# A hybrid conv/attention block with expert lookup: VectorE's static schedule places block 0's row tiles by an allowance per weight unit

## What was changed

`until` gets an allowance: it grows by 2.6 row tiles for each unit of modelled time that `until` is asked to cover, is cut off at 7 (the ring's slots), and a step of `block_rows` is placed only while it is above zero; `u_row` and `v_row` count what is used. The loops outside `until` do not look at it. In the queries, `choose(1, 0)` now waits in program order for all heads of block 0 to have been chosen, where it waited for all `peer_u` row tiles of block 0 and its gates; for this the head scores `tops` get two buffers, by the parity of the block. `HEAD_STEPS` was not used.

```diff
--- before.py
+++ after.py
@@ -40,7 +40,7 @@
 VP = 4
 DG = 4
 HG = 4
-HEAD_STEPS = 14
+ROWS_PER_UNIT = 2.6
 SLOPES = [float(np.float32(np.power(np.float32(2.0), np.float32(-8.0 * (h + 1) / NQ)))) for h in range(NQ)]
 
 GROUPS = ((0,), (1, 2, 3))
@@ -175,7 +175,7 @@
         pick = sb("pick", [P, 2, TOPK, TOPK])
         cand = sb("cand", [P, TOPK, TOPK])
         cand2 = sb("cand2", [P, TOPK * TOPK])
-        tops = sb("tops", [P, PH, TOPK])
+        tops = sb("tops", [P, 2, PH, TOPK])
         sumv = sb("sumv", [P, TOPK])
         sumi = sb("sumi", [P, TOPK], U32)
         sump = sb("sump", [P, 2, TOPK], U32)
@@ -646,7 +646,7 @@
                 heads.did(v.max(sumv[:, 8:16], cand2[:, :]))
                 heads.wait()
                 heads.did(v.max_index(sumi[:, 8:16], sumv[:, 8:16], cand2[:, :]))
-                heads.did(v.tensor_copy(tops[:, h, :], sumv[:, :]))
+                heads.did(v.tensor_copy(tops[:, m % 2, h, :], sumv[:, :]))
                 heads.wait()
                 heads.did(v.tensor_scalar(sump[:, 0, :], sumi[:, :], 4, None, ALU.logical_shift_right))
                 heads.did(v.tensor_scalar(sump[:, 1, :], sumi[:, :], TOPK - 1, None, ALU.bitwise_and))
@@ -665,18 +665,19 @@
                 v.wait_ge(idx_ready, PH * m + h + 1)
 
             def gate_shift(m):
-                gate_steps.did(v.tensor_copy(rs[:, 0, :], tops[:, :, 0]))
+                top = tops[:, m % 2, :, :]
+                gate_steps.did(v.tensor_copy(rs[:, 0, :], top[:, :, 0]))
                 gate_steps.wait()
-                v.tensor_tensor(tops[:, :, :], tops[:, :, :], rs[:, 0, :].unsqueeze(2).to_broadcast([P, PH, TOPK]),
-                                ALU.subtract).then_inc(sub_ready, 1)
+                v.tensor_tensor(top, top, rs[:, 0, :].unsqueeze(2).to_broadcast([P, PH, TOPK]), ALU.subtract)\
+                 .then_inc(sub_ready, 1)
 
             def gate_norm(m):
                 v.wait_ge(gexp_done, m + 1)
-                gate_steps.did(v.tensor_reduce(rs[:, 0, :], tops[:, :, :], AX.X, ALU.add))
+                gate_steps.did(v.tensor_reduce(rs[:, 0, :], tops[:, m % 2, :, :], AX.X, ALU.add))
                 gate_steps.wait()
                 gate_steps.did(v.reciprocal(rs[:, 1, :], rs[:, 0, :]))
                 gate_steps.wait()
-                v.tensor_tensor(gates[:, :].rearrange("p (h k) -> p h k", h=PH), tops[:, :, :],
+                v.tensor_tensor(gates[:, :].rearrange("p (h k) -> p h k", h=PH), tops[:, m % 2, :, :],
                                 rs[:, 1, :].unsqueeze(2).to_broadcast([P, PH, TOPK]), ALU.mult).then_inc(gate_step, 1)
                 gate_steps.n += 1
 
@@ -684,13 +685,21 @@
                 g, bi = of_block(m)
                 return g.h[:, bi, :]
 
+            used = 0
+            budget = 0.0
+            upto = 0.0
+
             def u_row(m, n):
+                nonlocal used
+                used += 1
                 s, before = row_slot(m, 0, n)
                 v.wait_ge(gathered[s], 16 * (before + 1))
                 v.scalar_tensor_tensor(out=ring[:, s, :], in0=ring[:, s, :], scalar=1.0, in1=xy, op0=ALU.mult, op1=ALU.mult,
                                        accum_out=hid[:, n:n + 1]).then_inc(slot_used[s], 1)
 
             def v_row(m, n, last):
+                nonlocal used
+                used += 1
                 s, before = row_slot(m, 1, n)
                 v.wait_ge(gathered[s], 16 * (before + 1))
                 if last is None:
@@ -717,7 +726,7 @@
 
             BLOCKED = -1.0
             chosen = 0
-            passed = -1
+            heads_of_0 = 1
             ended = -1
             here = ("q",)
 
@@ -726,7 +735,7 @@
 
             def block_rows(m):
 
-                nonlocal passed, ended
+                nonlocal heads_of_0, ended
                 g, bi = of_block(m)
                 while m == 1 and chosen < 1:
                     yield BLOCKED
@@ -745,6 +754,7 @@
                 for h in range(PH):
                     if m == 0 and h + 1 < PH:
                         choose(0, h + 1)
+                        heads_of_0 = h + 2
                         if h + 1 == PH - 1:
                             gate_shift(0)
                             aside("gexp", 0)
@@ -767,7 +777,6 @@
                 v.wait_ge(gelu_done, m + 1)
                 v.tensor_tensor(hact[:, :], hact[:, :], gates[:, :], ALU.mult).then_inc(hact_ready, 1)
                 v.wait_ge(hact_ready, m + 1)
-                passed = m
                 yield 0.3
                 last = None
                 for n in range(HK):
@@ -825,10 +834,14 @@
 
             def until(t):
 
-                nonlocal turns
+                nonlocal turns, budget, upto
+                budget = min(budget + ROWS_PER_UNIT * (t - upto) / g2.unit_us, float(RING))
+                upto = t
                 while clock < t:
                     turns += 1
-                    if (turns % 5 and step_taps()) or step_rows() or step_taps():
+                    before = used
+                    if (turns % 5 and step_taps()) or (budget > 0 and step_rows()) or step_taps():
+                        budget -= used - before
                         continue
                     break
 
@@ -945,12 +958,12 @@
                         v.sem_inc(mix_done, 1)
 
             def dense(g):
-                nonlocal here, taps, clock, chosen
+                nonlocal here, taps, clock, chosen, upto
                 here = ("q",)
                 us, fast = g.unit_us, g.t / 960 + 0.16
                 glu_ok = [False] * 4
                 taps = all_taps(g, glu_ok)
-                clock = 0.0
+                clock = upto = 0.0
                 if g.n == 0:
                     v.memset(g.uT[:, :, 0:PAD], 0.0).then_inc(halo_done, 1)
                 until(U_GLU * us)
@@ -1035,7 +1048,7 @@
                         rank(g, 2 * it + b, 2 + b)
                     dense_op(t, 12 * g.nb * 0.29 + 1.4)
                     if g.n:
-                        while passed < 0:
+                        while heads_of_0 < PH:
                             step_rows()
                         choose(1, it)
                         chosen = it + 1
@@ -1098,7 +1111,7 @@
 
             def gexp(m):
                 act.wait_ge(sub_ready, m + 1)
-                act.activation(tops[:, :, :], tops[:, :, :], ACT.Exp).then_inc(gexp_done, 1)
+                act.activation(tops[:, m % 2, :, :], tops[:, m % 2, :, :], ACT.Exp).then_inc(gexp_done, 1)
 
             def gelu(m):
                 act.wait_ge(gate_step, 4 * m + 4)
```

## The program it belongs to

```python
# D_MODEL 2048, SEQ 512, one layer, 8 PEER heads, top 16 of 16384 experts for each head
h = x
a = rmsnorm(h); z = a @ w_in                      # conv input | q | k | v | two gates
y_conv = (silu(layernorm(causal_depthwise_conv31(a_part * sigmoid(gate_part))))) @ w_conv_out
y_attn = banded_sink_attention(q, k, v) @ w_attn_out
h = h + (g_conv * y_conv + g_attn * y_attn) @ w_out

xn = rmsnorm(h)                                   # PEER
q  = (xn @ peer_w_q) in 8 heads x 2 halves
s  = q . sub_keys                                 # 128 keys in each half
idx, top_s = best 16 sums of (top 16 of half 1) + (top 16 of half 2), for each head
gates = softmax(top_s)
hid = sum_d u_tab[idx][d] * xn[d]                 # 128 experts for each token
h   = h + sum_k gelu(hid)[k] * gates[k] * v_tab[idx[k]]
out = rmsnorm(h)
```

## Baseline

| | |
|---|---|
| median of 3 runs | 3667.11 us (3666.63 to 3669.73) |
| profiled execution | 3671.65 us, span 3669.9 us |
| PE / PEld busy | 2170.4 us (59%) / 1372.9 us (37%) |
| DVE busy | 2809.8 us (77%) |
| POOL busy | 972.2 us (26%) |
| gathers (software queue) | 1073.81 MB, 70.3% of 16 DMA engines |
| weights and the rest (hardware queue) | 239.25 MB, 19.8% |

### Profiler output for the unedited kernel

The page is one execution under the profiler, slowest core; times in us unless marked ns, Lnnn a source line. Parts: engine busy times, 40 slices in busy tenths (PEclk is TensorE's granted clock), DMA queues, the critical chain, the costliest instruction groups (busy, mean ns, idle before and its releaser), DMA issues.

```text
span 3669.9 us, 23325 instructions
## 1 busy us (share of the span) xinstructions
PE 2170.4 (59%) x8363; PEld 1372.9 (37%) x8363; DVE 2809.8 (77%) x3528; ACT 266.3 (7%) x597; POOL 972.2 (26%) x1032
## 2 busy tenths in 40 slices
PE   8989988999999688899000265500026550003565
PEld 8988855655555357765000022200012220001221
DVE  2711394678987858766999988899998889998776
ACT  2120101320020000010000000000000000000000
POOL 0000031011222323200333333333333334333332
PEclk9999999999999898999555577755557775556777
DMA  8887896558889999952799999999999999999998
GB/s 284 270 297 241 277 393 257 173 206 294 301 311 407 417 360 416 398 210 69 323 428 427 427 427 428 427 411 427 427 418 427 427 427 416 427 427 428 427 427 342
DMA packets 371602, 1314.54 MB, mean 358 GB/s; under 512 B 20208, under 2 KB 237600, under 8 KB 238624
## 3 DMA queue, kind: packets, MB, share of 16 engines
q0 software_dynamic: 147456, 1073.81, 70.3%
q1 hardware_dynamic: 224032, 239.25, 19.8%
HBM read 1308.79 MB, written 4.19 MB: 358 GB/s over the span
## 4 chain that ended last, share of the span: by engine, by line
PE 45%; DMA 36%; DVE 14%; issue 2%; POOL 1%; ACT 1%; another core or an unknown queue 1%; DVEq 0%; POOLq 0%; SPq 0%; ACTq 0%
PE PS L326 33%; DMA ring<-in_peer_u,idx 17%; DMA ring<-in_peer_v,idx 14%; DVE ring L690 8%; PE PS L543 6%; PE PS L465 4%; DVE PS L701 3%; DMA raw<-in_w_out 2%; DMA raw<-in_w_in 1%; POOL ring L1281 1%; DMA B<-in_x 1%; PE PS L309 1%; DMA raw<-in_peer_w_q 0%; PE PS L368 0%
## 5 line engine op out<-in xcount | busy, mean ns | idle before, releaser
L543 PE MATMUL PS<-ring,O 128*128 128x512 f32 x768 | 557.7, 893 | 1359.8 <-DMA ring<-in_peer_v,idx 1359.8
L690 DVE SCALAR_TENSOR_TENSOR ring<-ring,PS 128x2048 f32<-128x2048 f32 x512 | 1160.5, 2285 | 52.1 <-DMA ring<-in_peer_u,idx 32.7
L701 DVE SCALAR_TENSOR_TENSOR PS<-ring,hact,PS 128x2048 f32<-128x2048 f32 x412 | 970.2, 2355 | 200.6 <-DMA ring<-in_peer_v,idx 144.0
L1281 POOL DMA_INDIRECT ring<-in_peer_u,idx x512 | 491.8, 960 | 1746.1 <-DVE ring L690 1210.5
L543 PEld LDWEIGHTS PS<-ring,O 128*128 128x128 f32 x768 | 213.5, 292 | 1703.3 <-DMA ring<-in_peer_v,idx 1442.2
L1281 POOL DMA_INDIRECT ring<-in_peer_v,idx x512 | 479.4, 936 | 922.0 <-DVE PS L701 427.2
L326 PE MATMUL PS<-B,raw 128*128 128x384 f32 x1856 | 621.3, 494 | 38.1 <-DMA raw<-in_w_in 37.0
L326 PEld LDWEIGHTS PS<-B,raw 128*128 128x128 f32 x1856 | 353.9, 193 | 287.5 <-DMA raw<-in_w_in 39.7
L326 PE MATMUL PS<-ring,raw 128*128 128x128 f32 x2880 | 335.3, 279 | 11.6 <-DMA raw<-in_peer_w_q 5.2
L326 PEld LDWEIGHTS PS<-ring,raw 128*128 128x128 f32 x2880 | 331.5, 196 | 14.1 <-DMA raw<-in_peer_w_q 5.3
L465 PE MATMUL PS<-raw,A 128*128 128x256 f32 x768 | 179.4, 398 | 31.7 <-DMA raw<-in_w_out 20.1
(11 more groups left out here) (217 smaller groups left out, 1190.3 us busy)
## 6 DMA issues: line engine op xcount, KB each, us to landing
raw<-in_w_in SPq DMA_DIRECT2D x116, 1024.0 KB, 6.3
raw<-in_w_out SPq DMA_DIRECT2D x32, 1024.0 KB, 7.9
raw<-in_peer_w_q SPq DMA_DIRECT2D x32, 1024.0 KB, 5.5
raw<-in_w_attn_out SPq DMA_DIRECT2D x16, 1024.0 KB, 6.3
raw<-in_w_conv_out SPq DMA_DIRECT2D x16, 1024.0 KB, 7.9
ring<-in_peer_u,idx POOLq DMA_INDIRECT x512, 14.5
ring<-in_peer_v,idx POOLq DMA_INDIRECT x512, 12.4
A<-in_x SPq DMA_DIRECT2D x3, 1024.0 KB, 9.7
```

Source lines behind the costliest of these rows:

```text
L543: ins = pe.matmul(PS[:, b, :], diag[:, j % DG, :], ring[:, s, b * 512:(b + 1) * 512], start=j == 0, stop=j == HK // VP - 1)
L690: v.scalar_tensor_tensor(out=ring[:, s, :], in0=ring[:, s, :], scalar=1.0, in1=xy, op0=ALU.mult, op1=ALU.mult, accum_out=hid[:, n:n + 1]). ...
L701: v.scalar_tensor_tensor(out=xy, in0=ring[:, s, :], scalar=hact[:, n:n + 1], in1=xy, op0=ALU.mult, op1=ALU.add).then_inc(slot_used[s], 1)
L1281: pool.indirect_dma_start(ring[:, s, :], None, table[0], bass.IndirectOffsetOnAxis(idx[:, m, n:n + 1], 0)).then_inc(gathered[s], 16)
```

## Timing with the edit

Slower: a run takes 2.2% more time than it did.

The changed kernel takes 3747.74 us (median of four runs, 3745.81 to 3750.87) against 3667.74 us before: 80 us more, ratio 1.0218 (95% interval 1.0201 to 1.0236). The profiled execution took 3750.87 us, span 3748.9 us.

What follows compares the result with a forecast made beforehand. The prediction took the kernel from 1800 us to the end to be bound by the gathers at 427 GB/s. Its terms summed as 3667 - 75 + 189 + 5 = 3786 us; it forecast 3782 us, range 3745 to 3815.

Steps and rivals of the forecast that it cites:

- how many row tiles are left over: Block 0 in the second dense pass: about 77 of its 256 row tiles left for after the pass.
- what one costs: After the dense pass: 2.46 us for each leftover row tile, 1.05 MB bound by the gathers; 77 make 189 us.
- that the idle DMA engines of the queries do not help: Last queries: the modelled clock leaves room for no row tiles there while the DMA engines stand nearly idle at 22 GB/s.
- the gain of the dense pass: Second dense pass: gathers crowding out the weights less saves 75 us, with small losses elsewhere.
- four stretches: Dense pass before: TensorE worked 33.8 of 45 us and 66.5, 87.9 and 84.7 of 100 us, 72 us idle.
- the work at the handover: Between block 0 and block 1: block 0's final addition and block 1's norm add some 5 us.
- The way to the other side: Dense pass: schedule packs more into the mix, only some 25 row tiles left over, 3649 us; faster by over 0.2%: 0.07.

## Looking back

### Why the prediction was right on the direction and had the gain too small

**The main cause.** VectorE's program is fixed in order, and the allowance of 2.6 row tiles per weight unit, capped at 7, placed 180 of block 0's 256 row tiles in the second dense pass. The other 76 ran behind it, one every 2.46 us, in front of everything that blocks 1 to 3 still had to do. With these 76 left out the kernel took 3559.87 us, 111 us under the kernel before, where the changed kernel stands 80 us over it: the leftover costs 188 to 191 us, and the shorter dense pass gives back 108 to 111 us.

**Right: how many row tiles are left over.** The prediction walked through the program's modelled clock: 7 row tiles in the first 10 units where some 30 had stood, at most 7 in each three units of the mixes because the top-up of 7.8 is cut off, and none in the last queries, where the modelled work fills the modelled time. That gave 28, 73, 130, 172 and 179 placed by units 26, 50, 74, 90 and 93. The program's own count is 29, 75, 131, 173 and 180, and 32 had stood in the first 10 units. 76 were left where 77 had been said.

**Right in size, for a reason that was not the one given: what one costs.** It was priced at 2.46 us, as 1.05 MB of a stretch bound by the gathers at 427 GB/s. The trace has 76 in 186.8 us, 2.46 us each. But from 1643 to 1830 us VectorE waits for no gather; the gathers wait for VectorE to free a slot of the ring (total us, times, longest; the longest is the wait through the queries, in which VectorE frees none):

```profile
POOL ring L1294 <- DVE PS L710: 279.2, 73, 169.8
```

And with three row tiles put behind each query pair VectorE starts them 2.46 us apart there too (1520.75, 1523.21, 1525.67 us), while the DMA engines move 175 GB/s. So 2.46 us is VectorE's own pace for a `peer_v` row tile, an instruction of 2.36 us and 0.1 us until the next. That it equals the time of the gather is chance, and the size of this term was in part luck.

**Right: that the idle DMA engines of the queries do not help.** The profile after has 84 GB/s and no gather issued from 1500 to 1600 us. With three row tiles put behind each query pair the kernel took 3704.67 us, 43 to 46 us less than the changed one, and TensorE's 21.98 us for a query pair did not move.

**Wrong in size: the gain of the dense pass.** It was put at 75 us, from 72 us of idle time on TensorE in four stretches. It was 114 us by the trace and 108 to 111 us by the time. Two things were missing. Idle time also lay outside those four stretches (9.7 us from 545 to 570 us, 6.5 us from 1500 to 1600 us): ahead of the three groups of matmuls that waited, 84.7 us went. Of this, 9.9 us was not a wait on weights but on VectorE, behind a reload of x that the gathers had slowed to 30.5 us. And the same matmuls ran 28.9 us shorter: the four stretches had a granted clock of 0.85 to 0.95 before, and those shown of the kernel after have 1.00. The matmuls of the output product took 379 ns at the median and up to 796 ns before, at most 455 ns after: 796 ns is about twice 379 ns, as 2.4 GHz is twice 1.2 GHz, TensorE's two levels. The rows of before had shown the lower clock; the sum read only the idle time beside it. The Trainium skill, page "TensorE: Matmul & The Clock Gate", section "HAM oscillation — how this bites in real kernels", says that a wait on DMA between two pieces of work can throttle the array to half rate, so that the next piece starts there; this trace agrees: behind a wait of 4.22 us on weights, at 1454.87 us before, the first matmuls of the output product start 0.427 us apart and the later ones of the same group 0.216 us apart.

**Oversized: the work at the handover,** put at 5 us. The final addition of block 0 starts at 1829.98 us and block 1 at 1834.98 us, but the norm between them (2.4 us) was there before as well, while the addition had been done inside the dense pass; the change adds 2.4 us.

**The sum again.** 3667 - 111 + 76 x 2.46 + 2 = 3745 us, against 3747.7 us measured. The prediction's own sum gave 3786 us, and the forecast of 3782 us is 4 us under it without a reason given. The measured time is 34 us under the forecast and 3 us above the lower end of its range (3745 to 3815), nearly all of it from the gain that was put too low. The way to the other side that the prediction named, only some 25 row tiles left over, needs a program that goes on without a brake after the first stretch. That kernel was run: with the allowance binding in the first 10 units alone, 26 row tiles were left over and it took 3691.62 us, 20.6 us over before, since the dense pass then gains only 46 to 49 us. Fewer leftovers and the full gain do not come together in that way.

**Nothing from the rest of the change.** With the allowance taken off and the score buffers and the looser condition kept, the kernel took 3669.58 us, 0.9996 of before (0.9987 to 1.0006).

### What to carry to other kernels

A rate limit in a program whose order is fixed when it is built must be checked against the number of items it has to place: count what is left over at the end of the stretch (here 76 of 256), and price it by the stretch into which it falls. A cap on saved-up allowance acts whenever the scheduler looks in less often than the cap allows for (here every three units, 7.8 against 7), so the rate that is reached is under the one that is written. When gathers crowd out the weights of a dense stage, the loss is the idle time plus the slower matmuls behind each wait, here 85 and 29 us. A limit on a row tile's cost that is worked out from one engine's rate should be held against who waits for whom: here the gathers and VectorE both need 2.46 us, and VectorE is the one that sets the pace.

### What the runs showed of the hardware

- Gathers and weights share the DMA engines, and the weights come late while the total rate is at its highest. The DMA issues of the kernel before and of the kernel after (engine, count, KB each, median us from issue to landing):

```profile
raw<-in_w_out SPq DMA_DIRECT2D x32, 1024.0 KB, 7.9
...
B<-in_x SPq DMA_DIRECT2D x1, 3072.0 KB, 30.5
```

```profile
raw<-in_w_out SPq DMA_DIRECT2D x32, 1024.0 KB, 6.3
...
B<-in_x SPq DMA_DIRECT2D x1, 3072.0 KB, 15.1
```

  The 3 MB reload of x, issued by the same engine as the weights, took twice as long before, with 408 GB/s in all from 1332 to 1363 us, as after, with 356 GB/s from 1260 to 1280 us. Single transfers were hit harder than the medians show: the weights of `w_conv_out` issued at 1224.03 us before landed at 1288.51 us, 64 us later. From 1300 to 1400 us the gathers and weights of the kernel after made 378 GB/s with no idle time on TensorE; those of the kernel before made 389 GB/s with 12 us of it. The Trainium skill, page "DMA: Bandwidth & Descriptors", section "Issuing engines are not separate DMA queues", says that transfers started by different engines run on the same 16 DMA engines and interleave; this case agrees: the times to landing above are those of SyncE's transfers, and what changed was when GpSimd's gathers were issued.
- In the leftover stretch VectorE's row tiles (L710, 2.36 us each, started 2.46 us apart) leave the DMA engines at 423 to 428 GB/s, which is 2.45 to 2.48 us for one row tile. VectorE sets the pace, and faster gathers alone would not lower the price. A faster VectorE alone would hardly lower it either: no slice of either kernel shows more than 428 GB/s.
- With the allowance in the first stretch alone (3691.62 us), attention, GLU and mixes still gained 17.3 us. The waits on weights in that part fell from 33.5 us before to 17.0 us, and to none in the kernel after. The program placed 80 row tiles in the second mix there, where it placed 87 before and 56 after. Whether it was these seven fewer, or the queue of weights that no longer starts late, was not tried apart.
